# 288, 256 and 272 columns in place of three times 272, in the stages that carry 16 meta columns

## The diff under test

In a_in, mlp0, v and k, rounded inputs and rests now lie behind each other in one row of a tile (`x3`, `x4`, `x5`, `f0`): 272 rounded columns, then 272 rests, whose first 16 belong to the meta tokens. So the first 288 columns of a row are all rounded inputs and the rests of the meta columns. The product with `high` takes these 288 columns (`rw`) into 288 columns of the bank; the one for the rests takes 256 (the tokens), into columns 16 to 272; the one with `low` takes 272 as before. The meta columns' rests arrive in columns 272 to 288, and VectorE adds them to columns 0 to 16 (`fold_meta`) ahead of each eviction. Rows have a pitch of 576 words (x4, x5) or 544 (x3, f0), where it was 320 (gh4, gh5, fh) or 272 (gh3). The weight rows of a_in stand 256 words apart, no longer 272. Two semaphores are joined into one (`rope_lv_in`), one is new (`meta_sum`).

```diff
+WIDE, PITCH = TB + META, 576
-ROW = 320
+M0 = {"a_in": 0, "mlp0": 20, "v": 84, "k": 92}
...
+        def pair_rows(name, pitch, word):
+            x, w = at(name, [P, KT, pitch], word, F32R)
+            return x[:, :, 0:TB], x[:, :, TB:2 * TB], x[:, :, 0:WIDE], w
+        gh3, gl3, gw3, w = pair_rows("x3", 2 * TB, GB)
+        gh4, gl4, gw4, w = pair_rows("x4", PITCH, GX)
+        fh, fl, fw, w = pair_rows("f0", 2 * TB, HID)
+        gh5, gl5, gw5, w = pair_rows("x5", PITCH, GX)
...
-            if U0["a_in"] <= u < U0["a_out"]:
-                return 8, 256, 272
...
+                    ow, ol_, w = o, o, h
+                    if rw is not None:
+                        w = rw(kt)
+                        ow = [acc[:, 2 * (pair % 2) + n, 0:WIDE] for n in range(2)]
+                        ol_ = [acc[:, 2 * (pair % 2) + n, TOK] for n in range(2)]
                     first, last = kt == 0, kt == 8 * nhalf - 1
                     for n in range(2):
-                        pe.matmul(o[n], hw[:, k, c[n]], h, start=first and not (packed and n), stop=False,
+                        pe.matmul(ow[n], hw[:, k, c[n]], w, start=first and not (packed and n), stop=False,
                     for n in range(2):
-                        pe.matmul(o[n], hw[:, k, c[n]], l, start=False, stop=False, ...)
+                        pe.matmul(ol_[n], hw[:, k, c[n]], l, start=False, stop=False, ...)
                     for n in range(2):
                         m = pe.matmul(o[n], lw[:, k, c[n]], h, start=False, stop=last, ...)
...
+            def fold_meta(b, n):
+                a = acc[:, 2 * (b % 2):2 * (b % 2) + 2, :]
+                dve.tensor_copy(meta_lo[:, :, :], a[:, :, TB:WIDE]).then_inc(meta_sum, 1)
+                dve.wait_ge(meta_sum, 2 * n - 1)
+                dve.tensor_tensor(a[:, :, 0:META], a[:, :, 0:META], meta_lo[:, :, :], ALU.add).then_inc(meta_sum, 1)
+                dve.wait_ge(meta_sum, 2 * n)
...
                         dve.wait_ge(unit_done, i * (2 * per) + (k + 1))
+                        if T == TB:
+                            fold_meta(b, i * 2 + (M0[name] + b_off + pr + 1))
                         h = hT[:, ds(i * 4 + 2 * pr, 2), add]
                         dve.tensor_tensor(h, h, acc[:, 2 * (b % 2):2 * (b % 2) + 2, 0:T], ALU.add).then_inc(acc_free, 1)
```

More of the change, by code:

```diff
@@ L192, in mixer_moe_rnn_attention @@
         zb, w = at("zb", [P, 2, 2, TB], w)
+        meta_lo, _ = at("meta_lo", [P, 2, META], w)
         pos2, w = at("pos2", [P, 32], w)
@@ L294, in mixer_moe_rnn_attention @@
         pick, w = at("pick", [P, 20], w)
-        gh3, w = at("gh3", [P, KT, TB], GB, F32R)
-        gl3, w = at("gl3", [P, KT, TB], w, F32R)
+        def pair_rows(name, pitch, word):
+            x, w = at(name, [P, KT, pitch], word, F32R)
+            return x[:, :, 0:TB], x[:, :, TB:2 * TB], x[:, :, 0:WIDE], w
+        gh3, gl3, gw3, w = pair_rows("x3", 2 * TB, GB)
+        assert w <= HID
         xr, w = at("xr", [P, RT, TB], GA)
@@ L310, in mixer_moe_rnn_attention @@
         bands = (band_even, band_odd)
-        GX = HID - 2 * KT * ROW
+        GX = HID - KT * PITCH
         assert GX >= GA + RT * TB
[L314 to L325, removed]
+        gh4, gl4, gw4, w = pair_rows("x4", PITCH, GX)
+        fh, fl, fw, w = pair_rows("f0", 2 * TB, HID)
+        assert w <= HID + 2 * KT * TB
+        gh5, gl5, gw5, w = pair_rows("x5", PITCH, GX)
+        x6, w = at("x6", [P, KT, 2, S], GX, F32R)
+        gh6, gl6 = x6[:, :, 0, :], x6[:, :, 1, :]
         q2, w = at("q2", [P, 2, 2, S], w)
-        assert w <= GX + KT * ROW
-        gl6, w = at("gl6", [P, KT, S], GX + KT * ROW, F32R)
-        pt2, w = at("pt2", [P, 5, P], w)
         assert w <= HID
@@ L334, in mixer_moe_rnn_attention @@
         osq, w = at("osq", [P, 2, S], w)
+        pt2, w = at("pt2", [P, 5, P], w)
         assert w <= GX
@@ L346, in mixer_moe_rnn_attention @@
         fl1, w = at("fl1", [P, KT, S], w, F32R)
-        oh, w = at("oh", [P, KT, S], GX, F32R)
-        ol, w = at("ol", [P, KT, S], GX + KT * ROW, F32R)
+        xo2, w = at("xo2", [P, KT, 2, S], GX, F32R)
+        oh, ol = xo2[:, :, 0, :], xo2[:, :, 1, :]
         gh7, w = at("gh7", [P, KT, S], GA, F32R)
@@ L363, in mixer_moe_rnn_attention @@
         acc_free = sem("acc_free")
+        meta_sum = sem("meta_sum")
         aux_in, tables_in, mask_ready = sem("aux_in"), sem("tables_in"), sem("mask_ready")
@@ L408, in mixer_moe_rnn_attention @@
         hid_sq = sem("hid_sq")
-        rope_in, lv_in, dl_z, dl_exp = (sem(n) for n in ("rope_in", "lv_in", "dl_z", "dl_exp"))
+        rope_lv_in, dl_z, dl_exp = (sem(n) for n in ("rope_lv_in", "dl_z", "dl_exp"))
         v_mm, v_out, k_done, q_done = (sem(n) for n in ("v_mm", "v_out", "k_done", "q_done"))
@@ L615, in unit @@
             def unit(u, slot, half, nhalf, pair, rh, rl, mid=None, free=None, need=None, tile_of=None, packed=False, parts=False, ks=range(8),
-                     mid_at=3, also=None):
+                     mid_at=3, also=None, rw=None):
                 pe.wait_ge(lo_half if parts else lo_ready, u + 1)
@@ L634, in unit @@
                         o = [acc[:, 2 * (pair % 2) + n, 0:h.shape[-1]] for n in range(2)]
+                    ow, ol_, w = o, o, h
[3 more added lines that the diff above has]
+                        ol_ = [acc[:, 2 * (pair % 2) + n, TOK] for n in range(2)]
                     first, last = kt == 0, kt == 8 * nhalf - 1
                     for n in range(2):
-                        pe.matmul(o[n], hw[:, k, c[n]], h, start=first and not (packed and n), stop=False,
-                                  skip_group_check=packed)
+                        pe.matmul(ow[n], hw[:, k, c[n]], w, start=first and not (packed and n), stop=False,
+                                  skip_group_check=packed or rw is not None)
                     for n in range(2):
-                        pe.matmul(o[n], hw[:, k, c[n]], l, start=False, stop=False, skip_group_check=packed)
+                        pe.matmul(ol_[n], hw[:, k, c[n]], l, start=False, stop=False, skip_group_check=packed or rw is not None)
                     for n in range(2):
-                        m = pe.matmul(o[n], lw[:, k, c[n]], h, start=False, stop=last, skip_group_check=packed)
+                        m = pe.matmul(o[n], lw[:, k, c[n]], h, start=False, stop=last, skip_group_check=packed or rw is not None)
                     if k == mid_at and mid is not None:
@@ L676, in _, with pairs_stage @@
             x1 = (lambda kt: gh1[:, kt, :]), (lambda kt: gl1[:, kt, :])
-            def pairs_stage(name, npairs, nhalf, rh, rl, first=None, hook=None, b_off=0, u_off=0, mid=None):
+            def pairs_stage(name, npairs, nhalf, rh, rl, first=None, hook=None, b_off=0, u_off=0, mid=None, rw=None):
                 n = npairs // 2
@@ L688, in body @@
                             unit(i * (2 * nhalf) + k, k % SLOTS, h, nhalf, b, rh, rl, free=i * 2 + (b - 1), tile_of=k,
-                                 need=first if fresh and pr == 0 else None, mid=mid if fresh and k == U0[name] else None)
+                                 need=first if fresh and pr == 0 else None, mid=mid if fresh and k == U0[name] else None, rw=rw)
                             if fresh and pr == 0 and h == 0 and hook is not None:
@@ L1220, in mid @@
                             unsort(t)
-                unit(k, k % SLOTS, h, 2, b, lambda kt: gh3[:, kt, :], lambda kt: gl3[:, kt, :],
+                unit(k, k % SLOTS, h, 2, b, lambda kt: gh3[:, kt, :], lambda kt: gl3[:, kt, TOK], rw=lambda kt: gw3[:, kt, :],
                      free=b - 1 if p >= 2 else B0["down"] + 4, need=need_g(16) if p == 0 else None, mid=mid)
@@ L1235, in _, with mlp @@
                           psx if g % 2 == 0 else acc, u % 5 == 0, u % 5 == 4)
-            def mlp(name, r, split, h, l, T, base):
+            def mlp(name, r, split, h, l, T, base, gw=None, aw=None):
                 ah, al = (fh, fl) if T == TB else (fh1, fl1)
+                tok = TOK if T == TB else QT
+                g_wide = None if gw is None else lambda kt: gw[:, kt, :]
+                a_wide = None if aw is None else lambda kt: aw[:, kt, :]
                 for c in range(4):
-                    pairs_stage(name, 8, 2, lambda kt: h[:, kt, 0:T], lambda kt: l[:, kt, 0:T],
+                    pairs_stage(name, 8, 2, lambda kt: h[:, kt, 0:T], lambda kt: l[:, kt, tok], rw=g_wide,
                                 first=need_g(8 * split) if c == 0 else None,
                                 hook=(lambda: stats(r, T)) if c == 0 else None, b_off=16 * c, u_off=32 * c)
-                    pairs_stage(name, 8, 2, lambda kt: ah[:, kt, :], lambda kt: al[:, kt, :],
+                    pairs_stage(name, 8, 2, lambda kt: ah[:, kt, :], lambda kt: al[:, kt, tok], rw=a_wide,
                                 first=need_hid(base + 8 * c), b_off=16 * c + 8, u_off=32 * c + 16)
-            mlp("mlp0", 2, 3, gh4, gl4, TB, 0)
```

(20 more changed lines are left out.)

## What the kernel has to compute

```python
meta = jnp.broadcast_to(meta_tokens[None], (B, N_META, D_MODEL))
h = jnp.concatenate([meta, x], axis=1)                       # 16 + 256 columns
proj = rmsnorm(h, a_norm_g) @ a_w_in                          # stage a_in: 2048 -> 5120
...
h = h + jnp.square(jax.nn.relu(rmsnorm(h, g) @ w1)) @ w2      # stage mlp0: 2048 -> 8192 -> 2048
kv = rmsnorm(h, kv_norm_g) @ w_kv                             # stages k and v: 2048 -> 4096
q = rmsnorm(h, b_norm_g) @ b_w_q                              # from here on, tokens alone: 256 columns
```

## Baseline

| | |
|---|---|
| time, median of 3 runs | 3230.53 us (3226.7 to 3230.78) |
| span of the profiled execution | 3224.9 us |
| PE busy | 3178.9 us, 99% of the span, 25869 products |
| DVE busy | 1893.1 us, 59% |
| ACT busy | 1516.5 us, 47% |
| the chain that ended last | PE 90%, DVE 4%, ACT 2%, DMA 2%, issue 1%, POOL 1% |
| largest wait of PE on one line | 3.7 us in all (L637 for `low` of L1956) |

### One profiled run, no edit

One profiled execution on the slowest core, in us unless ns is written; L12 is line 12 of the kernel. 1 busy time (PEld: TensorE's weight loads), 2 busy tenths in 40 slices (PEclk: granted clock), 3 DMA queues, 4 the chain that ended last, 5 costly groups with the idle time before them and its releaser, 6 DMA issues.

```text
span 3224.9 us, 59751 instructions
## 1 busy us (share of the span) xinstructions
PE 3178.9 (99%) x25869; PEld 3080.5 (96%) x25869; DVE 1893.1 (59%) x1696; ACT 1516.5 (47%) x1612; POOL 200.6 (6%) x173
## 2 busy tenths in 40 slices
PE   9999999999999999999999999999999999999998
PEld 8998889999889999999999999999999999999998
DVE  7755554766777655554544445545786555555454
ACT  5455444665556754443433334443465444434343
POOL 1140000000031200000000000100011000000001
PEclk9999999999999999999999999999999999999999
DMA  7564443898865455555555555555545666666664
GB/s 254 158 185 136 147 135 118 274 300 286 289 215 172 143 166 182 171 180 174 181 176 176 182 172 180 177 177 176 157 131 158 195 196 190 192 193 194 195 194 145
DMA packets 552497, 598.40 MB, mean 186 GB/s; under 512 B 9920, under 2 KB 531136, under 8 KB 552320
## 3 DMA queue, kind: packets, MB, share of 16 engines
q1 hardware_dynamic: 550416, 589.18, 57.9%
q0 software_dynamic: 1760, 6.59, 0.7%
q10 hardware_dynamic: 144, 0.01, 0.0%
HBM read 593.64 MB, written 2.10 MB: 185 GB/s over the span
## 4 chain that ended last, share of the span: by engine, by line
PE 90%; DVE 4%; ACT 2%; DMA 2%; issue 1%; POOL 1%; SPq 0%; DVEq 0%; POOLq 0%; ACTq 0%
PE acc L637 25%; PE acc L642 25%; PE acc L640 25%; DVE low L1956 1%; PE acc L1106 1%; PE acc L1108 1%; PE acc L1107 1%; PE psx L1207 1%; ACT high L1366 1%; DMA raw<-in_w_expert_gate 1%; PE psx L1189 1%; PE acc L1189 1%; PE psx L1187 1%; PE acc L1187 1%; PE acc L1188 1%
## 5 line engine op out<-in xcount | busy, mean ns | idle before, releaser
L637 PE MATMUL acc<-gh,high 128*128 128x256 f32 (+1 forms) x4416 | 899.3, 285 | 5.4 <-DVE low L1956 3.7
L642 PE MATMUL acc<-gh,low 128*128 128x256 f32 (+1 forms) x4416 | 887.1, 283 | 0.0
L640 PE MATMUL acc<-gl,high 128*128 128x256 f32 (+1 forms) x4416 | 886.8, 283 | 0.0
L2243 DVE TENSOR_TENSOR low<-raw,high 128x2048 fp32r<-128x2048 f32 x264 | 605.0, 2292 | 386.7 <-ACT high L1602 386.7
L1956 DVE TENSOR_TENSOR low<-raw,high 128x2048 fp32r<-128x2048 f32 x261 | 605.9, 2325 | 314.4 <-ACT high L1366 313.5
L1602 ACT ACTIVATE high<-raw 128x2048 fp32r<-128x2048 f32 x264 | 505.4, 1914 | 487.0 <-DMA raw<-in_mlp_w 480.1
L637 PEld LDWEIGHTS acc<-gh,high 128*128 128x128 f32 x4416 | 680.5, 188 | 20.1 <-issue 12.8
L642 PEld LDWEIGHTS acc<-gh,low 128*128 128x128 f32 x4416 | 679.0, 189 | 0.0
L640 PEld LDWEIGHTS acc<-gl,high 128*128 128x128 f32 x4416 | 676.7, 188 | 0.0
L1366 ACT ACTIVATE high<-raw 128x2048 fp32r<-128x2048 f32 x261 | 498.7, 1915 | 318.1 <-DMA raw<-in_w_kv 64.5
L642 PE MATMUL acc<-fh,low 128*128 128x272 f32 (+1 forms) x2048 | 409.1, 281 | 0.0
(11 more groups left out here) (475 smaller groups left out, 3567.9 us busy)
## 6 DMA issues: line engine op xcount, KB each, us to landing
raw<-in_mlp_w SPq DMA_DIRECT2D x256, 1024.0 KB, 5.4
raw<-in_w_in SPq DMA_DIRECT2D x59, 1024.0 KB, 5.3
raw<-in_a_w_in SPq DMA_DIRECT2D x40, 1024.0 KB, 5.0
raw<-in_w_expert_up SPq DMA_DIRECT2D x32, 1024.0 KB, 6.0
raw<-in_w_expert_down SPq DMA_DIRECT2D x32, 1024.0 KB, 5.1
raw<-in_w_kv SPq DMA_DIRECT2D x32, 1024.0 KB, 5.5
raw<-in_w_expert_gate SPq DMA_DIRECT2D x28, 1024.0 KB, 5.6
raw<-in_a_w_out SPq DMA_DIRECT2D x20, 1024.0 KB, 5.0
```

Source lines behind the costliest of these rows:

```text
L637: pe.matmul(o[n], hw[:, k, c[n]], h, start=first and not (packed and n), stop=False, skip_group_check=packed)
L640: pe.matmul(o[n], hw[:, k, c[n]], l, start=False, stop=False, skip_group_check=packed)
L642: m = pe.matmul(o[n], lw[:, k, c[n]], h, start=False, stop=last, skip_group_check=packed)
L2243: dve.tensor_tensor(tile(low, k, k % SLOTS), tile(raw, k, k % SLOTS), tile(high, k, k % SLOTS).bitcast(F32), ALU.subtract)\
```

## Expected

The prediction took TensorE, busy all the time at full clock, to bound the kernel where the change acts. 3230.5 - 8.3 (products) + 1 (folds) - 1 (a_in rows) gave about 3222 us, from 3206 to 3236 in 8 cases of 10.

## Measured

Change in run time: +0.24%.

The kernel takes 3237.27 us after the change (median of 8 runs, 3235.26 to 3241.07) and 3229.76 us before it (8 runs on the same chip): a ratio of 1.0024 with a 95% interval of 1.0015 to 1.0033. It became slower by some 7.5 us.

What follows compares the result with a forecast made beforehand.

Steps and rivals of the forecast that it cites:

- its frame: In a_in, mlp0 and tail, TensorE is always busy at full clock; column sums stay 3 times 272, so product distance counts.
- the term of the folds: Ahead of evictions: 100 folds on VectorE, some 0.4 us each, nearly all of 40 us hidden, 1 us left at stage boundaries.
- The two prices that it read: From the windows before the change: 123.0 ns per product of 272 columns, 113.0 ns per product of 256.
- The microsecond to be gained from a_in's new rows: In a_in, moved weight rows and input rows were to save a microsecond or so.
- the price of three products as the sum of what each width costs by itself: In the four stages, 366.4 instead of 369.0 ns per set of three; over 3200 sets, 8.3 us less.
- the strongest way to the other side: In the four stages, 288 columns cost 137 ns, rests miss 113 ns: 4 ns more per set, 3243 us; slower: 0.19.

## Review

### Why the prediction was wrong

The prediction said faster by 8 us; the kernel became slower by 7.5 us (3229.76 to 3237.27 us, ratio 1.0024 [1.0015, 1.0033]).

Right were its frame and, but for its size, the term of the folds. TensorE bounds the stages of the change: it is busy all the time at the full granted clock before and after. The folds, the two small operations on VectorE that add the meta columns' rests, were forecast at some 0.4 us each time and hidden but for 1 us: they take 191 and 199 ns, some 0.58 us from the first one's start to that of the eviction behind them, VectorE still idles in front of them, and TensorE's waits did not grow (largest row 3.9 us, was 3.7). That the sum of columns is the same, and that only a price out of proportion to columns could bring a gain, was right as well. The two prices that it read, 123.0 and 113.0 ns, stood to within 0.3 ns for products among their like (123.3 and 113.3 from start to start). The microsecond to be gained from a_in's new rows, for which it gave no row, did not show: a_in took 285.7 us before and 286.0 after, and 288.8 with the new places and three times 272 columns.

The step that failed is the price of three products as the sum of what each width costs by itself, "130.4 + 113.0 + 123.0 = 366.4 instead of 369.0 ns", and in it the 113.0 ns for 256 columns. The prediction took the price of a width from a stage in which all products have that width and put it among products of other widths. A price is here the distance from a product's start to the next one's; a set of six are the products of one tile of the contraction with two blocks of outputs, two of each kind. In mlp0 of the changed kernel 256 columns took 117.5 to 120 ns from start to start, while 288 took 130 to 131, as forecast, and 272 took 122.5 to 124: three products took 370 to 374 ns. The run that narrowed the rests alone, 272 and 256 and 272 columns at the old places, shows what the 113 ns were worth: 813 products in 100 us of mlp0, as with three times 272. Two products of six had lost 16 columns each, and nothing came of it. With all six at 256 columns at the same places, 885 fit, 113 ns each. With 16 products of one width after each other, 288 columns took 133 ns and 256 columns 119, so order does not bring the 113 back either.

The main cause of the measured loss is therefore the distance between TensorE's products in mlp0, v and k: at the old places 16 columns taken from the rests give back nothing, and 16 columns added to the first product cost 5 ns. With the new products put at the old places alone, a set of six takes 750 ns (802 in 100 us) instead of 740, and the kernel 3243.5 us against 3230.7. In the changed kernel, mlp0 grew from 758.0 to 764.4 us, v and k by 1.3 us and a_in by 0.3, 8.0 us in all. Of the strongest way to the other side that the prediction named, one half happened: the rests don't reach 113 ns. The other half, 137 ns for 288 columns, did not. The loss was 6.3 ns for a set of six in mlp0, where it had said 4 ns for three.

The rows' new places (rounded inputs and rests behind each other, rows 544 or 576 words apart) have a part, but not that of a sum. With the new places and three times 272 columns the kernel took 3251.4 us (799 products in 100 us, 753 ns a set). So old products at old places take 740 ns, new products at old places 750, old products at new places 753, and new products at new places 740 to 749, changing from one stretch of some 95 us to the next. In a_in, where three times 272 columns in rows 272 words apart had already taken 748 ns a set, new places and new products together changed nothing. Why the two losses partly cancel is open. So is what in TensorE sets these speeds: the start of the rests in the bank does nothing, their start in the row 3 ns of 740; ordering by width brought 6 ns a set for narrowed rests, where the prices promise 20, and lost 2 ns for the full mix. Equal products of 256 columns run at 113.3 or at 117.8 ns in one and the same stage of the kernel before, constant until other work comes between, and in another execution of that stage the same units had the other speed. So the price also depends on something that neither widths nor places settle, and the runs do not show what.

The Trainium skill, page "TensorE: Matmul & The Clock Gate", section "Back-to-back issue gap", gives an isolated gap of N/2.4 + 2.5 ns, and says that in a real kernel the spacing is set by the weight load and the product together. By the first, an estimate from that page, 16 columns cost 6.7 ns and three products cost 347.5 ns in either split. The traces have 10 ns from 256 to 272 columns among their like (113.3 and 123.3), 133 ns for 288 with 16 of them in a row, and 370 to 377 ns for three, so here the measurement decides. What it says of the spacing fits what the runs show, that a product's price is not that of its columns, but no run here changed the loads alone.

### What to carry to other kernels

A price per product that was read where all products are alike holds for such a sequence and not for a single product in another one: before a split into unequal widths, measure a set of the very widths, in the very order. The time of a whole program can move by some us in stages that were not touched (here 6.5 us ahead of a_in from one execution to another), so compare the touched stages by their own spans. When the columns of a sequence add up to the same, expect nothing from sharing them out differently, and count widening as a cost and narrowing as no gain until a run shows otherwise. And when one stage without a single wait got slower, compare the counts of products in equal stretches of both traces: 813, 806 and 885 in 100 us said here what busy shares of 99% could not.

### What was not expected of the hardware

- The speed of a steady sequence is exact and comes in levels. A set of six took 680 or 707 ns with 256 columns alone, 740 or 753 with three times 272 at the old and new places of mlp0, and 750 with the mix at the old places, constant for the length of a passage (95 us in mlp0), while DMA, ScalarE and VectorE started and stopped beside it.
- Taking 32 of 1632 columns out of a set changed 740 ns by 0 ns (the rests took 120 ns a product in place of 123, their wider neighbours 125), or by 3 ns when the rests were read from the start of their row.
- In the changed kernel, passages over the same tile (`x4`), with the same widths and banks, alternated between 740 and 747 ns a set: windows of 94 us from 1530 and from 1721 us hold 765 and 757 products.
- Ordered by width, a unit with narrowed rests was faster (some 5.87 us, where sets in turn took 5.92; mlp0 6 us under that of before), while the full mix in the same order was slower than in turn (mlp0 771.1 against 768.5 us).
- The same units of the first stage, the same code at the same places, took 680 ns a set in one execution and 707 in another.
